# Entry rows split in two, the context's rows moved, and two pieces of the delta stage moved behind the last inversion level

## The chip, the cores and the metric

The kernel runs on one core of one Trainium2 chip. The metric is the device time of one execution in microseconds (us); the time before is the median of three runs. Engines are named as in the profile: PE is TensorE (its weight loads are PEld), DVE is VectorE, ACT is ScalarE, POOL is GpSimd, SP is SyncE, which here only issues DMAs.

## The reference

Two blocks run in sequence over 256 rows of width 1024, all in float32. The parts that the change touches:

```python
# first block, layer 0
xn   = rmsnorm(x, a_norm)
proj = xn @ w_in                                   # q, k, v | z | b_raw, a_raw (16 columns)
qkv  = silu(causal_dwconv(proj[..., :3072], conv_w))
q, k = l2norm(q heads) * 128**-0.5, l2norm(k heads)
beta = sigmoid(b_raw)
g    = -exp(A_log) * softplus(a_raw + dt_bias)     # the gates
o    = chunk_gated_delta_rule(q, k, v, beta, g)    # a triangular solve per chunk, then a scan
h    = x + (rmsnorm(o, out_norm_w) * silu(z)) @ w_out
h    = h + conv_ffn(rmsnorm(h, f_norm[0]))
# layer 1: chunk attention, then a second conv_ffn (up1, down1)
# second block
hc   = modulate(rmsnorm(ctx, norm1_g), csh1, csc1) # the context's rows, needed by win_pe
mod  = silu(c) @ w_mod + b_mod                     # the modulation sums
```

## The kernel before, in words

Every matrix product in float32 is made of three products on parts: ACT copies a weight unit of 512 KB (`raw`, a ring of four) into a rounded high part `wH`, DVE subtracts it and leaves the low part `wL`, and PE adds high by high, high by low and low by high (`three`, lines 568 to 570). `wH` and `wL` are rings of four units (SPLIT). `hi` and `lo` are these two steps; `ahead(.., c)` does them for units c + 4 and c + 5. The SP queue issues the weights' DMAs in one fixed order and waits only for a free slot of `raw`. All engines run fixed, hand-written orders and meet at counting semaphores.

**Entry** (L1135 to L1147, L1658 to L1668, L1785 to L1804, L2662 to L2674). `x` comes in with one DMA of 1 MB ahead of the constants, the table of columns and the first weights; the conditioning rows (`gate1`, `gate2`) and two smaller tables are issued at the same time on the POOL and ACT queues. ACT squares the rows, DVE and POOL make the inverse root, DVE scales both row tiles, PE turns them (`turn_rows`, 16 transposes), ACT and DVE make the high and low parts `xH` and `xL`. PE then multiplies x with the 16 gate columns (`baH`, `baL`, 24 products into 16 rows), waits for DVE to copy them out and turns them, before it begins `qkv`. The chain of small operations of the gates (`gates`, `gates_act`) follows at once on DVE and ACT.

**qkv** has twelve blocks of 48 products of 256 columns. Per block ACT copies the bank out (`stage`), makes two units' high parts and later a SiLU; DVE does the convolution (2 scalings, 6 multiply-adds of 256) and two units' low parts.

**Delta stage** (`delta_front_pe`, `delta_pe`, and their counterparts). The front builds the decay matrices and the 8x8 inverses by DVE, while PE does the four z blocks, products of k with k, and the turning of v and k to token rows (`to_tok`, six groups of four heads; ACT copies them out, POOL multiplies some by row factors). After the last z block PE sums the squares of the queries (`query_sums`, 32 instructions that move 32 columns each) and multiplies k with q (`products(g, 0)`). Four levels of the inversion follow (LEVELS; the last is `final`), each of a product, a turn and a product on PE with masks and additions on DVE and copies on ACT; DVE slips modulation sums (`mod_sums`, L1958) in between. Then the scan's products (`heads`).

**Context rows.** In `up1` (22 blocks of the second feed-forward layer), after its head of two blocks, PE turns the context's rows, and ACT and DVE scale them and split them into `xcH`, `xcL` (`scaled`, with the buffer `xvc`), which only `win_pe` reads, after `down1`. POOL may fetch further modulation weights only when that is over, since their ring lies on `xvc`.

Of the kernel before, what the change touches and what calls it, by code (L numbers as in the profile page):

```python
# [111 lines left out]
STAT = {n: i for i, n in enumerate(("a", "f0", "kv", "f1", "ctx", "x2", "n1", "n2", "fin"))}  # L112
# [11 lines left out]
TAPS = {"up0": 0, "up1": 44}  # L124
DOWN_TURN_BANKS = (4, 6, 5, 7)
# [9 lines left out]
TOK_HEAD = [(16, 0), (20, 0), (8, 0), (12, 0), (16, 1), (20, 1)]  # L135
TOK_BANK = (4, 5, 6, 7, 6, 7)
# [70 lines left out]
def build(nc, a, out):  # L207
    with ExitStack() as ctx:
# [70 lines left out]
        hf, = place(16, ("hf", [P, TT, D]))  # L279
        zL, = place(0, ("zL", [P, KD, SEQ], F32R))  # L280
# [49 lines left out]
        x_in = sem("x_in")  # L330
# [157 lines left out]
        def _(sp):  # L488
# [45 lines left out]
            sp.dma_start(h[:], a["x"].rearrange("o (t p) d -> p (o t) d", p=P)).then_inc(x_in, 16)  # L534
            sp.dma_start(cst[:], a["consts"]).then_inc(consts_in, 16)
            sp.dma_start(cols[:], a["cols"]).then_inc(consts_in, 16)
# [26 lines left out]
        def _(pe):  # L563
# [38 lines left out]
            def feature_major(name, x, between=None, n=None):  # L602

                def body(i, j):
                    if name in r_order and j == 3:
                        pe.wait_ge(r_done, r_order.index(name) + 1)
# [11 lines left out]
                turns(pe, BLOCKS[name][1], body, between=between)  # L618
# [29 lines left out]
            def down(name, count):  # L648
# [11 lines left out]
                turns(pe, count - 2, body)  # L660
# [34 lines left out]
            def turn_rows(n, rows=xn):  # L695

                for t in range(TT):
                    pe.wait_ge(xn_done, 2 * NORMED[n] + t + 1)
                    for k in range(KD):
                        o = (k % 2) * SEQ + t * P  # L700
                        tr = nc.tensor.transpose(ps[AUX + k // 2][:, o:o + P], rows[:, t, k * P:(k + 1) * P], ident)  # L701
                        if t == 1 and k % 2:
                            tr.then_inc(turned, 1)
# [11 lines left out]

            def delta_front_pe():

                def query_sums():

                    pe.wait_ge(q_sq, 1)  # L720
                    pe.wait_ge(tok_act, 6)
                    for t in range(TT):
                        for n in range(8):
                            o = (8 * t + n) * 32
                            last = mm(ps[7][:, o:o + 32], tok[:, t, n], K_["ones"][:, 0:32], start=True, stop=True)
                    last.then_inc(q_ss, 1)

                def row(g):
                    pe.wait_ge(dg_pool, g + 1)
                    mm(ps[AUX + g][:], K_["ones"], dG[g].rearrange("p a b -> p (a b)"),  # L730
                       start=True, stop=True).then_inc(row_pe, 1)

                def to_tok(q):

                    if q < 4:
                        pe.wait_ge(mt_act, q + 1)
                    else:
                        pe.wait_ge(tok_act, q - 1)
                    f0, t = TOK_HEAD[q]
                    for f in range(4):  # L740
                        tr = nc.tensor.transpose(ps[TOK_BANK[q]][:, f * P:(f + 1) * P],
                                                 feat[:, f0 + f, t * P:(t + 1) * P], ident)
                    tr.then_inc(tok_pe, 1)
# [42 lines left out]
                to_tok(4)  # L786
                to_tok(5)
                z(3)
                query_sums()
                pe.wait_ge(dbl_dve, 4)  # L790
                pe.wait_ge(exp_act, 4)
                for g in range(4):
                    if g == 3:
                        pe.wait_ge(q_eps, 1)
# [7 lines left out]
            def delta_pe():  # L802
# [30 lines left out]
                def heads(bank, lhs, rhs, needs=None):  # L833
                    for hb in range(2):
# [12 lines left out]
                heads(4, lambda n: feat[:, 8 + n, P:2 * P], lambda n: T_[:, n], lambda hb: pe.wait_ge(scan_act, 3 + hb))  # L847
                heads(0, lambda n: feat[:, n, P:2 * P], lambda n: T_[:, n])
# [290 lines left out]
            for k in range(KD):  # L1139
                last = three(ps[AUX][0:16, 0:SEQ], [baH[:, k], baL[:, k]], [y[:, k] for y in X], k == 0, k == KD - 1)  # L1140
            last.then_inc(ba_done, 1)
            pe.wait_ge(ba_rows, 1)
            for t in range(TT):
                last = nc.tensor.transpose(ps[AUX + 1][:, 16 * t:16 * t + 16], stage[0:16, 0, 0, t * P:(t + 1) * P],
                                           ident[0:16, 0:16])
            last.then_inc(ba_done, 1)
            feature_major("qkv", X, between=gate_sums)  # L1147
# [13 lines left out]
            feature_major("up1", Y, n="f1", between=lambda: turn_rows("ctx", ctx_in))  # L1161
            ready("ctx")
            down("down1", F_TILES)
# [18 lines left out]
        def _(act):  # L1182
# [82 lines left out]
            def staging(name, func=ACT.Copy, after=None, between=None, before=None, before_last=None):  # L1265
# [1655 lines left out]
```

## Time and profile before

| what | value |
|---|---|
| median of three runs | 1102.48 us (1100.16 to 1104.35) |
| the profiled execution's own time | 1103.81 us |
| its span, first to last instruction | 1102.0 us |
| mean granted clock of PE | 0.983 |
| PE busy | 1035.4 us (94%) |
| DVE busy | 860.3 us (78%) |
| ACT busy | 586.5 us (53%) |
| POOL busy | 93.4 us (8%) |
| DMA | 193.26 MB, mean 175 GB/s |

Busy time is summed per engine over one execution; the profiled execution's own time holds 1.8 us more than the span, which begins with the first instruction and ends with the last. A granted clock of 1.00 is 2.4 GHz and 0.50 is 1.2 GHz.

### The profile page before, as it was taken

The page shows a single profiled execution, that of the slowest core. Times are in us where ns is not written, and L with a number is a line of the kernel's source. Part 1 is how long each engine was busy: PE and PEld are TensorE (multiplying, and loading weights), DVE is VectorE, ACT ScalarE, POOL GpSimd, SP SyncE. Part 2 cuts the span into 40 slices and gives each one's busy share as a digit, 9 for nine tenths or more (in the row PEclk, how much of TensorE's full clock was granted, in tenths as well). Part 3 has the DMA queues.
Part 4 walks back from the last instruction along what each step waited for, and adds up shares of the span by engine and source line. Part 5 has one row for each costly group of instructions (what it writes and reads, how often), then busy time and mean ns, then how long its engine had stood idle before and what let it go on. Part 6 is the DMA issues. An engine that isn't in the chain of part 4 may idle for free.

```text
span 1102.0 us, 20435 instructions
## 1 busy us (share of the span) xinstructions
PE 1035.4 (94%) x7432; PEld 951.1 (86%) x7432; DVE 860.3 (78%) x1548; ACT 586.5 (53%) x993; POOL 93.4 (8%) x108
## 2 busy tenths in 40 slices
PE   3999999899999999999999999999999879999995
PEld 2998998799999889978999998888767579998884
DVE  3899988778989888875799899777787765557765
ACT  3556613356666546475776665456444444445552
POOL 0102422100000010000000000001100100000001
PEclk9999999899999999999999999999999998999998
DMA  8567243178766795934777667734312045676860
GB/s 246 134 177 226 77 135 115 61 230 231 204 191 190 247 294 168 308 110 155 207 218 202 194 200 273 251 97 150 116 58 72 24 116 174 192 202 220 281 229 38
DMA packets 216943, 193.26 MB, mean 175 GB/s; under 512 B 6896, under 2 KB 194416, under 8 KB 216752
## 3 DMA queue, kind: packets, MB, share of 16 engines
q1 hardware_dynamic: 206832, 159.24, 47.9%
q0 software_dynamic: 8864, 33.05, 8.9%
q8 instruction: 38, 0.62, 0.2%
q10 hardware_dynamic: 1184, 0.14, 0.1%
q14 instruction: 25, 0.20, 0.1%
HBM read 191.35 MB, written 1.06 MB: 175 GB/s over the span
## 4 chain that ended last, share of the span: by engine, by line
PE 76%; DVE 12%; issue 5%; ACT 3%; DMA 2%; POOL 1%; SPq 0%; POOLq 0%; DVEq 0%; ACTq 0%
PE ps L568 23%; PE ps L569 23%; PE ps L570 23%; DVE cv L1958 2%; DVE wL L1936 2%; DMA raw<-in_a_w_in 1%; DMA raw<-in_f_w_up 1%; ACT wH L1193 1%; PE ps L839 1%; PE ps L1029 1%; PE ps L701 1%; PE ps L1007 1%; ACT p_b L1451 0%; PE ps L749 0%; DVE U_ L2221 0%
## 5 line engine op out<-in xcount | busy, mean ns | idle before, releaser
L1193 ACT ACTIVATE wH<-raw 128x1024 fp32r<-128x1024 f32 x298 | 310.2, 1059 | 220.8 <-PE ps L570 190.7
L1936 DVE TENSOR_TENSOR wL<-raw,wH 128x1024 fp32r<-128x1024 f32 x298 | 355.8, 1219 | 71.4 <-ACT wH L1193 69.8
L568 PE MATMUL ps<-yH,wH 128*128 128x256 f32 x704 | 195.2, 277 | 1.2 <-DVE wL L1936 1.2
L569 PE MATMUL ps<-yL,wH 128*128 128x256 f32 x704 | 194.4, 276 | 0.0
L570 PE MATMUL ps<-yH,wL 128*128 128x256 f32 x704 | 194.4, 276 | 0.0
L568 PE MATMUL ps<-xH,wH 128*128 128x256 f32 x512 | 143.4, 280 | 2.1 <-DVE xL L1936 1.4
L569 PE MATMUL ps<-xL,wH 128*128 128x256 f32 x512 | 143.0, 279 | 0.0
L570 PE MATMUL ps<-xH,wL 128*128 128x256 f32 x512 | 142.9, 279 | 0.0
L568 PEld LDWEIGHTS ps<-yH,wH 128*128 128x128 f32 x704 | 132.2, 188 | 1.5 <-DVE wL L1936 1.4
L569 PEld LDWEIGHTS ps<-yL,wH 128*128 128x128 f32 x704 | 132.2, 188 | 0.1
L570 PEld LDWEIGHTS ps<-yH,wL 128*128 128x128 f32 x704 | 132.1, 188 | 0.0
L568 PE MATMUL ps<-wH,aH 128*128 128x512 f32 x304 | 118.4, 390 | 0.0
L569 PE MATMUL ps<-wL,aH 128*128 128x512 f32 x304 | 118.3, 389 | 0.0
L570 PE MATMUL ps<-wH,aL 128*128 128x512 f32 x304 | 118.3, 389 | 0.0
L568 PEld LDWEIGHTS ps<-xH,wH 128*128 128x128 f32 x512 | 97.5, 191 | 2.7 <-issue 1.8
L568 PE MATMUL ps<-wH,xH 128*128 128x256 f32 (+1 forms) x304 | 95.8, 315 | 1.8 <-DVE xL L1936 1.0
L570 PEld LDWEIGHTS ps<-xH,wL 128*128 128x128 f32 x512 | 97.1, 190 | 0.0
L569 PEld LDWEIGHTS ps<-xL,wH 128*128 128x128 f32 x512 | 97.0, 189 | 0.0
L570 PE MATMUL ps<-wH,xL 128*128 128x256 f32 (+1 forms) x304 | 93.5, 308 | 0.0
L569 PE MATMUL ps<-wL,xH 128*128 128x256 f32 (+1 forms) x304 | 93.4, 307 | 0.0
L1794 POOL DMA_DIRECT2D modw<-in_w_mod_t x48 | 26.5, 553 | 567.3 <-DVE modc L1958 513.1
L2757 DVE SCALAR_TENSOR_TENSOR cv<-stage,cols,cv 128x254 f32<-128x254 f32 (+1 forms) x176 | 73.2, 476 | 0.2
(410 smaller groups left out, 1914.2 us busy)
## 6 DMA issues: line engine op xcount, KB each, us to landing
raw<-in_f_w_up SPq DMA_DIRECT2D x88, 512.0 KB, 4.9
raw<-in_w_ff SPq DMA_DIRECT2D x64, 512.0 KB, 4.3
modw<-in_w_mod_t POOLq DMA_DIRECT2D x48, 512.0 KB, 4.8
raw<-in_f_w_down SPq DMA_DIRECT2D x44, 512.0 KB, 4.4
raw<-in_a_w_in SPq DMA_DIRECT2D x32, 512.0 KB, 4.9
raw<-in_w_in SPq DMA_DIRECT2D x22, 512.0 KB, 4.2
raw<-in_w_kv SPq DMA_DIRECT2D x16, 512.0 KB, 4.8
raw<-in_a_w_out SPq DMA_DIRECT2D x8, 512.0 KB, 3.4
```

The costliest lines, as they stand in the source:

```text
L568: mm(o, l[0], r[0], start=first, stop=False, skip_group_check=check)
L569: mm(o, l[0], r[1], start=False, stop=False, skip_group_check=check)
L570: return mm(o, l[1], r[0], start=False, stop=last, skip_group_check=check)
L701: tr = nc.tensor.transpose(ps[AUX + k // 2][:, o:o + P], rows[:, t, k * P:(k + 1) * P], ident)
L839: last = mm(ps[bank + hb][:, x * P:(x + 1) * P], lhs(n), rhs(n), start=True, stop=True)
L1007: mm(ps[ATT_PAIR[s][t]][:], aqT[64 * s:64 * s + 64, j, t * P:(t + 1) * P], akT[64 * s:64 * s + 64], start=True, stop=True).then_inc(s_pe, 1)
L1029: last = mm(ps[ATT_PAIR[s][0]][r:r + 64, 0:SEQ], v, apT[s][:, k], start=k == 0, stop=k == 3)
L1193: fn(wH[:, c % SPLIT], raw[:, c % RAW], ACT.Copy).then_inc(hi_done, 1)
L1794: pool.dma_start(mod_tile(m), a["w_mod_t"][m * P:(m + 1) * P, :]).then_inc(mod_in[m % MOD_RING], 16)
L1936: return tt(o, x, hi.bitcast(F32), ALU.subtract)
L1958: nc.vector.tensor_tensor_reduce(o, w, (gate1, gate2)[v][:], 1.0, 0.0, ALU.mult, ALU.add, modc[:, m, v:v + 1]).then_inc(mod_used, 1)
L2757: c = stt(o[:, d:], x[:, 0:SEQ - d], w, o[:, d:], ALU.mult, ALU.add)
```

## The change: what it does

**Entry.** x comes in as two DMAs of 512 KB, each with its own semaphore; the identity (64 KB of the constants) and the columns are issued first on the ACT queue; the gate columns `baw`, `rows_a`, the rest of the constants and the conditioning rows are issued on POOL's queue after the second inverse root. Squares, inverse root and scaling are done per row tile. The gate product moves into `qkv` ahead of its block 3 and its turning behind that block, the gate chain on DVE into blocks 4, 6 and 7, that of ACT behind the SiLUs of blocks 4 and 5, the running sums of the gates ahead of the last block. `qkv` is written out on ACT and DVE, and its first block uses each pair of `xH`, `xL` as it comes (after both of its weight units).

**Delta stage.** The order of the turns is v, v, v, v, k, k. The two of k and `query_sums` leave the front; they come behind the last level, into banks 1, 2 and 0. Eight of the sums (row tile 0) come ahead of the scan's first products and eight behind them. DVE's two modulation sums inside the last level come later, POOL multiplies k after z.

**Context.** Turning and scaling move from `up1` to `down1`, after its fourth tile, with banks 0 to 3 and a buffer of their own (`xvd`); POOL's wait for the context is dropped.

```diff
-TOK_HEAD = [(16, 0), (20, 0), (8, 0), (12, 0), (16, 1), (20, 1)]
-TOK_BANK = (4, 5, 6, 7, 6, 7)
+TOK_HEAD = [(16, 0), (20, 0), (16, 1), (20, 1), (8, 0), (12, 0)]
+TOK_BANK = (4, 5, 6, 7, 1, 2)
+GATES_AT = (4, 6, 7)
 # SP
-            sp.dma_start(h[:], a["x"].rearrange("o (t p) d -> p (o t) d", p=P)).then_inc(x_in, 16)
-            sp.dma_start(cst[:], a["consts"]).then_inc(consts_in, 16)
-            sp.dma_start(cols[:], a["cols"]).then_inc(cols_in, 16)
+            for t in range(TT):
+                sp.dma_start(h[:, t], a["x"][0, t * P:(t + 1) * P, :]).then_inc(x_in[t], 16)
 # PE, delta front and scan
                 small_rows()
-                to_tok(4)
-                to_tok(5)
                 z(3)
-                query_sums()
                 pe.wait_ge(dbl_dve, 4)
                 pe.wait_ge(exp_act, 4)
+                pe.wait_ge(tok_act, 4)
...
+                to_tok(4)
+                to_tok(5)
+                query_sums(0)
                 pe.wait_ge(dbl_dve, 4 + 8 * len(LEVELS))
                 pe.wait_ge(scan_pool, 1)
                 heads(4, lambda n: U_[:, n], lambda n: tok[:, 0, 16 + n])
-                pe.wait_ge(scan_pool, 2)
+                query_sums(1)
+                pe.wait_ge(scan_pool, 5)
                 heads(6, lambda n: tok[:, 0, 8 + n], lambda n: P_[:, n], ...)
 # PE, entry
-            pe.wait_ge(consts_in, 48)
+            pe.wait_ge(ident_in, 16)
             turn_rows("a")
-            ready("a")
-            pe.wait_ge(c_ready, 1)
-            for k in range(KD): ...                      # the gate product
+            def beta_product(j):
+                if j == 3:
+                    pe.wait_ge(c_ready, 1)
+                    for k in range(KD): ...              # the gate product
-            feature_major("qkv", X, between=gate_sums)
+            feature_major("qkv", X, n="a", between=beta_turn, ahead_of=beta_product, before_last=gate_sums)
-            feature_major("up1", Y, n="f1", between=lambda: turn_rows("ctx", ctx_in))
+            feature_major("up1", Y, n="f1")
+            def context_turned():
+                pe.wait_ge(bank_free, BANK["win"])
+                turn_rows("ctx", ctx_in, 0)
+            down("down1", F_TILES, between=context_turned)
 # ACT
+            act.dma_start(cst[:, 0:P], a["consts"][:, 0:P]).then_inc(ident_in, 16)
+            act.dma_start(cols[:], a["cols"]).then_inc(cols_in, 16)
+            def gates_behind(i, j):
+                silu_a(i, j)
+                if j in (4, 5):
+                    gates_act(j - 4)                     # part 1 waits for DVE's g_dve 3
 # DVE, inversion levels
-                    mod_sums(2)
+                    if not final:
+                        mod_sums(2)
...
                 mod_sums(4)
+                dve.wait_ge(q_ss, 2)
+                ts(q_floor, ps[0]..., EPS, HK * EPS, ALU.add, ALU.mult).then_inc(q_eps, 1)
+                mod_sums(2)
 # DVE, qkv
+                    if j in GATES_AT:
+                        gates(GATES_AT.index(j))         # ahead of free(name, i, j) of blocks 4, 6, 7
```

## Rows read from the trace of the kernel before

**Rows 1.** The page's chain that ended last: share of the span by engine.
```profile
PE 76%; DVE 12%; issue 5%; ACT 3%; DMA 2%; POOL 1%; SPq 0%; POOLq 0%; DVEq 0%; ACTq 0%
```

**Rows 2.** DMA view of 0 to 40 us: GB/s in 1 us slices; an issue with its landing.
```profile
GB/s 0 5 46 106 176 354 401 419 412 410 390 349 305 280 280 290 289 291 259 216 301 169 1 48 172 335 302 301 293 121 1 16 0 0 0 0 0 0 0 0
...
baw<-in_a_w_in ACTq DMA_DIRECT2D x1, 64.0 KB, 14.0
```

**Rows 3.** Timeline of the entry: start, duration (us), instructions, and idle time before.
```profile
8.66 1.06 ACT L1316 ACTIVATE xn<-h 128x1024 f32<-128x1024 f32 x1 [5.68 <-DMA h<-in_x]
...
11.97 1.42 DVE L1983 TENSOR_SCALAR xn<-h,rstd 128x1024 f32<-128x1024 f32 x2 [0.84 <-POOL rstd L1775]
...
14.01 3.68 PE L701 MATMUL ps<-cst,xn 128*128 128x128 f32 x16 [14.01 <-DMA cols<-in_cols]
...
15.88 1.06 ACT L1193 ACTIVATE wH<-raw 128x1024 fp32r<-128x1024 f32 x1 [0.28 <-DMA raw<-in_a_w_in]
16.84 3.00 ACT L1326 ACTIVATE xH<-ps,cols 128x256 fp32r<-128x256 f32 x8
...
18.11 3.22 DVE L1991 SCALAR_TENSOR_TENSOR xL<-ps,cols,xH 128x256 fp32r<-128x256 f32 x8
...
26.27 0.41 PE L570 MATMUL ps<-xH,baL 128*16 128x256 f32 x1
...
27.41 0.39 PE L568 MATMUL ps<-xH,wH 128*128 128x256 f32 x1
```

**Rows 4.** Timeline of the gate chain, first and last on DVE, ACT and POOL.
```profile
27.52 0.19 DVE L2130 COPY sm<-ps 128x32 f32<-128x32 f32 x1 [0.39 <-PE ps L1144]
...
28.61 1.28 ACT L1357 ACT_TABLE_LOAD   x1
...
31.16 0.17 DVE L2152 SCALAR_TENSOR_TENSOR sm<-sm 128x16 f32<-128x16 f32 x1
...
31.49 4.09 POOL L1818 TENSOR_TENSOR zs<-cst,sm 128x512 f32<-128x512 f32 x4 [19.55 <-DVE sm L2152]
```

**Rows 5.** DVE's timeline in qkv: block 0's scalings, then all of block 2.
```profile
33.81 1.92 DVE L2712 TENSOR_SCALAR cv<-stage,cols 128x256 f32<-128x256 f32 x2 [2.47 <-ACT stage L1275]
...
45.87 0.62 DVE L2712 TENSOR_SCALAR cv<-stage,cols 128x256 f32<-128x256 f32 x2 [0.34 <-ACT stage L1275]
46.40 2.45 DVE L2715 SCALAR_TENSOR_TENSOR cv<-stage,cols,cv 128x255 f32<-128x255 f32 x6
48.76 2.35 DVE L1936 TENSOR_TENSOR wL<-raw,wH 128x1024 fp32r<-128x1024 f32 x2
```

**Rows 6.** DVE's and PE's timelines in the delta front and at its end.
```profile
133.71 2.50 DVE L2215 TENSOR_TENSOR T_<-b,cst 128x512 f32<-128x512 f32 x4
...
129.39 1.04 PE L741 MATMUL ps<-cst,feat 128*128 128x128 f32 x8
135.92 3.65 PE L725 MATMUL ps<-cst,tok 128*128 128x32 f32 x32
139.41 5.45 PE L749 MATMUL ps<-feat 128*128 128x128 f32 x32
```

**Rows 7.** Busy time by stretch, one slice: PE, PEld, DVE, ACT, POOL, PEclk, DMA.
```profile
141.00:142.00 1.00, 1.00 (x7) 1.00 (x6) 0.45 (x1) 0.00 (x0) 0.00 (x0) 0.50 0.90 308
```

**Rows 8.** Timelines behind the last level: DVE's additions, PE's first scan products.
```profile
181.71 1.41 DVE L2266 TENSOR_TENSOR U_<-U_,ps 128x256 f32<-128x256 f32 x4
...
183.17 3.23 PE L839 MATMUL ps<-tok,U_ 128*128 128x128 f32 x16 [2.58 <-DVE U_ L2266]
186.19 2.45 PE L839 MATMUL ps<-feat,tok 128*128 128x128 f32 x16
```

**Rows 9.** Timelines in up1 (PE, DVE) and down1 (DVE).
```profile
550.07 1.97 PE L701 MATMUL ps<-cst,ctx_in 128*128 128x128 f32 x16 [1.27 <-DVE ctx_in L2765]
...
557.79 1.88 DVE L1936 TENSOR_TENSOR xcL<-xvc,xcH 128x512 fp32r<-128x512 f32 x3
...
689.39 1.23 DVE L1936 TENSOR_TENSOR wL<-raw,wH 128x1024 fp32r<-128x1024 f32 x1 [1.16 <-ACT wH L1193]
```

More of the change, by code:

```diff
@@ L327, in build @@
         ps = [ctx.enter_context(nc.psum_tensor(f"ps{b}", [P, 512], F32)) for b in range(8)]
-        x_in = sem("x_in")
+        x_in = [sem(f"x_in{t}") for t in range(TT)]
+        ident_in = sem("ident_in")
+        cols_in = sem("cols_in")
+        first_sq = sem("first_sq")
+        first_ms = sem("first_ms")
+        first_root = sem("first_root")
         consts_in = sem("consts_in")
@@ L659, in body @@
                     done.then_inc(unit_done, 1)
-                turns(pe, count - 2, body)
+                turns(pe, count - 2, body, between=between)
                 def last_tiles(j, t, c, w, last):
@@ L693, in turn_added, with turn_rows @@
                     turn_pair(b, AUX + b)
-            def turn_rows(n, rows=xn):
+            def turn_rows(n, rows=xn, first=AUX):
                 for t in range(TT):
@@ L1263, in projected, with staging @@
                     ahead(0, U(name) + 2 * j)
-            def staging(name, func=ACT.Copy, after=None, between=None, before=None, before_last=None):
+            def staging(name, func=ACT.Copy, after=None, before=None, before_last=None, unrolled=False):
                 def body(i, j):
@@ L1278, in body @@
                         after(i, j)
-                turns(act, BLOCKS[name][1], body, between=between, before_last=before_last)
+                if unrolled:
+                    for j in range(BLOCKS[name][1]):
+                        if j == BLOCKS[name][1] - 1:
+                            before_last()
+                        body(0, j)
+                else:
+                    turns(act, BLOCKS[name][1], body, before_last=before_last)
             def made(name, m):
@@ L1306, in down @@
                 made(name, count - 1)
-                turns(act, count - SPLIT, body)
+                if context:
+                    for j in range(count - SPLIT):
+                        body(0, j)
+                        if j == 3:
+                            context()
+                else:
+                    turns(act, count - SPLIT, body)
                 for j in range(count - SPLIT, count - 2):
@@ L1411, in delta_front_act @@
                 turned(3)
-                for q in range(6):
+                for q in range(4):
                     tok_rows(q)
@@ L1669, in _ @@
             hi(0, 0, 3)
-            gates_act()
+            act.wait_ge(early_in, 16)
+            st.put(fn(baH[:], baw[:], ACT.Copy))
             def silu_a(i, j):
@@ L2016, in first_tiles, with down @@
                 return parts
-            def down(name, count, gate=None):
+            def down(name, count, gate=None, context=None):
                 def body(i, j):
@@ L2029, in down @@
                         body(0, j)
+                        if context and j == 3:
+                            context()
                         if name == "ff2" and j == 18:
@@ L2659, in table @@
                 return tb[:, o:o + n] if t is None else tb[:, o + t * n // 2:o + (t + 1) * n // 2]
-            dve.wait_ge(x_in, 16)
-            normed("a", h)
-            dve.wait_ge(act_s, 1)
-            rest(baL[:], baw[:], baH[:]).then_inc(c_ready, 1)
+            for t in range(TT):
+                c = slice(t, t + 1)
+                dve.wait_ge(first_sq, t + 1)
+                ts(msq[:, c], ssq[:, c], 1.0 / D, EPS, ALU.mult, ALU.add).then_inc(first_ms, 1)
+                dve.wait_ge(first_root, t + 1)
+                ts(xn[:, t], h[:, t], rstd[:, c], None, ALU.mult).then_inc(xn_done, 1)
             lo(0, 0, 0)
+            dve.wait_ge(cols_in, 16)
             scaled("a", "a", lambda k: col("a_norm", k), None, xH, xL)
@@ L2719, in body @@
                                 marks[f] = st.put(c)
-                return body, 2 * taps - 1
-            body, each = conv("qkv", A_TAPS, QKV_TILES, lambda m, f: m * 2 + f)
-            blocks("qkv", body, each, between=gate_sums)
+                return body
+            body = conv("qkv", A_TAPS, QKV_TILES, lambda m, f: m * 2 + f)
+            for j in range(BLOCKS["qkv"][1]):
+                if j == BLOCKS["qkv"][1] - 1:
+                    gate_sums()
+                body(0, j)
+                ahead(0, U("qkv") + 2 * j)
             delta_front()
```

192 lines of the change are left out of this document (108 added, 84 removed).

## The prediction, made before the changed kernel was built or timed

> **What bounds the kernel now.** I read the page's chain that ended last first: PE holds 76% of it, DVE 12% [rows 1], so time is won only where PE waits for the chain of another engine, or runs at its lower clock, and an instruction taken from DVE or ACT alone brings nothing. So I went through the timeline at the three places that the change touches and looked for PE's idle time (the bracket behind a row) and for its pace.
>
> Entry: PE's first products start at 21.33 us, when `xL` is complete (18.11 + 3.22), and the first of qkv at 27.41 [rows 3]. In between stand 24 gate products, at 0.21 us each (the last starts at 26.27), and 0.7 us in which DVE copies and PE turns. In qkv 256 columns take 0.118 us (48 products in the 5.65 us of a block, below), so PE is at the lower of its two levels until about 26.7. What held `xL` up was ACT's first weight unit, which landed only at 15.88 [rows 3]: 3.4 MB were asked for ahead of it or with it.
>
> Delta front: PE and DVE reach 136 us together. DVE's last write of T_ ends at 136.2, and PE begins `query_sums` at 135.9 and `products(g, 0)` at 139.4, which take 5.45 us instead of the 3.65 that the 32 sums before them took [rows 6], since the granted clock is 0.50 there [rows 7].
>
> Behind the last level PE idles 2.58 us for `U_`, whose additions DVE begins only at 181.71, behind two modulation sums, and then needs 3.0 us for its first 16 products (183.17 to 186.19) [rows 8]. In up1 PE idles 1.27 us for the context's rows [rows 9].
>
> **The change, part by part.** The sum is made against the profiled execution: 1103.81 us, span 1102.0. The median is 1.33 us below it, and I take the saving off the median.
>
> *Entry, up to the first product of qkv.* The slices of rows 2 add up to 0.69 MB by 6 us, 1.09 by 7, 1.51 by 8, 1.92 by 9. With only x, the identity (0.06 MB) and the columns (0.28 MB) ahead of the weights, the first half of x lands at about 6.2, the second at 7.7 (it was 8.66), the first weight unit at 9.0. Row tile 0: square 1.2 to 7.4, then the inverse root and the scaling, which took 2.5 us for two tiles (squares done 10.9, rows done 13.4 [rows 3]) and take 1.9 for one: 9.35. Tile 1: its square ends at 8.9, DVE is free at 9.35, rows done 11.15. Transposes at 0.23 us [rows 3]: 9.4 to 11.2 and 11.2 to 13.0. `xH` (3.0 us) runs from 11.8, with the first pair turned, to 14.85; ACT's second weight unit to 15.9. DVE: first low part 11.15 to 12.35, `xL` (3.2 us) 12.7 to 15.9, second low part to 17.1. The first block waits for two units, so PE starts at 17.15: 10.25 us earlier. From this go: 2.3 us, because qkv now runs its first 24 products or so at the low pace (24 x (0.213 - 0.118)); 2.8 us for the gate products at the high pace (24 x 0.118) and 0.3 for the turn. Back comes 0.4: block 0's scalings took 1.92 us beside POOL's products where 0.62 is normal [rows 5], 1.3 late with 0.9 to spare. Net 5.2.
>
> *What the gates now cost in qkv.* Before, the chain ran from 27.52 to 31.33 on DVE while DVE waited for block 0 [rows 4]: free. In qkv a block of DVE is 0.62 + 2.45 + 2.35 less overlap, with 0.34 idle, 5.65 in all [rows 5]; behind a block's end the copy takes 0.6, the convolution 3.0, the first low part 1.15, which leaves 0.9 us until PE needs that unit. Part 0 (0.85 us, block 4) fits. On ACT the exponentials behind SiLU 4 bring a table load (1.28 [rows 4]) and about 0.5 of work: the copy of block 5 is 0.65 late, still fits. Behind SiLU 5 ACT waits for DVE's part 1, which comes after block 5's low parts, 6.9 us behind that block's end; the queued copy of block 6 is 2.1 late and PE stalls 1.1. Part 2 (nine operations, 2 us) stands ahead of block 7's convolution on a DVE that is already late: 1.8 more. Its last operation starts POOL's four products (4.09 us [rows 4]) beside that convolution; beside them the first scalings lost 1.3 us before, and I take 1.1. Together 4.0. Ends: 0, if DVE's slack takes it all, and 7.0, if DVE loses POOL's full 4.1. I take 4.0, by the one row that shows the two side by side. Entry and qkv: 5.2 - 4.0 = 1.2 (from -1.8 to 5.2).
>
> ScalarE's table loads by the Trainium skill: row 28.61 shows 1.28 us, and the next activation follows at once. The Trainium skill (ScalarE: Activation LUTs, What ACT_TABLE_LOAD costs) adds a drain of about 1.4 us to each switch. The change adds three switches; by the page, as an estimate, two of them would bring 2.8 us more of lateness and entry and qkv would come out at -1.6. The trace speaks against it.
>
> *Delta front.* Without `query_sums` and the two turns of k, PE has z(3) done 0.9 earlier, at 135.1, and waits for T_ until 136.2; the products start 3.3 us earlier (139.5 less 136.2). They follow 5.5 us of full products and 1 us of idle time instead of 32 small ones, so I take them at the sums' pace per instruction, 3.5 us instead of 5.3: 1.8. Together 5.1. DVE must not be next: one low part (1.2) to 137.4, four multiplications of 0.6 by 140.5, three low parts to 144.1, and the level's masks are wanted at 145.1. What is late next is T_ itself. Ends: 3.3, if the clock still falls, and 5.4, if T_ comes earlier because POOL's product collides elsewhere.
>
> *Behind the last level.* PE gets 8 transposes (0.9) and 8 sums, 16 instructions at 0.11 (1.75): 2.65 us in the 2.58 of idle time. `U_` is ready 2 us sooner, but PE is not free for it. The first scan products begin as before; warm they take 1.8 instead of 3.0, then the second 16 instructions take 1.75, and the next products, which took 2.3 (186.19 to 188.48) on a clock just coming back, take 1.8. 5.35 against 5.3: zero. POOL's product of k (1.9) waits for two copies of ACT, is done 3.5 us behind the level and wanted 6.2 behind it. Ends: -3, if the clock falls there as before, and 0.5.
>
> *Context.* The wait of 1.27 goes; the 1.97 of transposes is paid in down1 as it was in up1. In down1 DVE gets 4.4 us of scaling, where it idles 1.16 every second tile of 2.7 [rows 9], and the parts are made up to four tiles ahead: hidden. POOL's modulation fetches start 10 us sooner and compete with up1's weights: hidden too, as four units are ahead. 1.3 (from -1 to 1.5).
>
> Sum: 1.2 + 5.1 + 0 + 1.3 = 7.6 us. 1102.48 - 7.6 = 1094.9 us.
>
> **The rivals.**
>
> A, qkv takes the gates without a stall, as DVE's idle 0.34 per block and the ring of four units absorb them. For: PE had only one stall in qkv before. Against: 0.9 us of reserve per block. 4.0 more: 1090.9.
>
> B, the clock. The sums at 32 columns are what stood before the fall to 0.50 [rows 6, 7]; now 32 of these instructions stand between the last level and the scan. If PE falls to its lower level there, heads are 3.0 us slower: 1097.9. For: the fall at 139.5 came right behind such sums. Against: they come in halves, with full products around them.
>
> C, qkv stalls more: DVE and POOL exclude each other for all of POOL's 4.1 us. 3.0 more: 1097.9. The scalings of 1.92 speak for a loss, their multiply-adds at 2.45 against more. The Trainium skill (SBUF — State Buffer, on the pair of ports that DVE and GpSimd share) has this as an exclusive lock, held for a whole instruction, that a DVE instruction with two SBUF inputs needs as well. By that the multiply-adds would wait too, which is this rival's time.
>
> D, slower. `baw` is 1024 small packets, took 14.0 us to land [rows 2] and is now asked for at about 10.4, behind the second root; ACT waits for it ahead of block 0's copy. If it lands as before, at 24.4, block 0 ends just then (25.2): free. Each us beyond 25.2 stops qkv for a us. The whole gain is gone at 32.8, 22 us behind the issue; with the weights' DMAs on the same engines that can be. At 40: 1102.5 + 7 = 1109.7.
>
> E, the halves of x bring nothing, because the DMA engines share their rate and both land near 8.7, with the weight unit at 12: PE starts 2 us later than I say, 1096.9.
>
> **How the numbers follow.** Below 1097.0 and above 1108.0 lies what a measurement can tell from no change (0.5%, 5.5 us). Forecast 0.52 (its own range 1092 to 1097), A 0.14, B 0.11, C 0.11, D 0.06, E 0.06. Faster: nine tenths of the forecast, A, half of E and a sixth of B and C: 0.67; slower: most of D and what I have not seen, 0.06; the same: 0.27. Range 1089.5 to 1100.
>
> **What would show it.** Right: the first product of qkv near 17 us; block 0 ends near 25; PE idles 1 to 2 us ahead of the blocks 8 and 9, for `wL`; `products(g, 0)` 3.5 us long at clock 1.00 with about 1 us of idle time ahead; no idle time behind the last level; none in up1 at the context. Wrong: a first product at 20 or later; PE idle for `wL` in qkv over 6 us, or none; clock 0.50 in the scan's first products; a wait of ACT for `baw` beyond block 0; PE waiting for `aL` or `wL` after the context's turns in down1.

## The result, and the profile after

| | before | changed |
|---|---|---|
| median, runs interleaved on one chip (22 each) | 1102.41 us | 1099.16 us |
| lowest and highest | 1099.25 to 1109.57 | 1096.16 to 1104.36 |
| the profiled execution's own time | 1103.81 us | 1101.97 us |
| its span | 1102.0 us | 1100.2 us |

The ratio is 0.997 with a 95% interval of 0.9957 to 0.9984: 3.3 us faster (1.8 to 4.7), where 7.6 were forecast. Two later comparisons of the same kernel gave 0.9959 (0.9933 to 0.9984) and 0.9963 (0.9941 to 0.9986). The direction and the range held, but more than half of the gain is missing.

The page's chain that ended last, changed kernel; it answers to [rows 1]. DVE holds 15% of it where it held 12%.

```profile
PE 76%; DVE 15%; issue 4%; ACT 3%; DMA 1%; POOL 1%; POOLq 0%; ACTq 0%; DVEq 0%; SPq 0%
```

**The entry** of the changed kernel in its timeline (start, duration, instructions, idle time before), against [rows 3].

```profile
4.76 1.06 ACT L1695 ACTIVATE xn<-h 128x1024 f32<-128x1024 f32 x1 [1.81 <-DMA h<-in_x]
...
6.60 1.06 ACT L1695 ACTIVATE xn<-h 128x1024 f32<-128x1024 f32 x1 [0.69 <-DMA h<-in_x]
8.63 1.06 ACT L1209 ACTIVATE wH<-raw 128x1024 fp32r<-128x1024 f32 x1 [0.89 <-DMA raw<-in_a_w_in]
...
15.63 0.55 PE L574 MATMUL ps<-xH,wH 128*128 128x256 f32 x1 [4.25 <-DVE wL L1981]
...
24.81 0.62 DVE L2786 TENSOR_SCALAR cv<-stage,cols 128x256 f32<-128x256 f32 x2 [6.81 <-ACT stage L1291]
```

PE starts on qkv at 15.63 instead of 27.41, 11.8 us earlier (10.25 forecast), and DVE has block 0 at 24.81 instead of 33.81: 9.0 earlier, as the first block runs at the lower clock.

**qkv**, the timelines of DVE, POOL and PE around its blocks 7 to 9, and DVE's last convolution. In [rows 5] the same two lines of a block take 0.62 and 2.45.

```profile
69.51 1.44 DVE L2786 TENSOR_SCALAR cv<-stage,cols 128x256 f32<-128x256 f32 x2
70.88 4.80 DVE L2789 SCALAR_TENSOR_TENSOR cv<-stage,cols,cv 128x255 f32<-128x255 f32 x6
...
69.77 4.44 POOL L1861 TENSOR_TENSOR zs<-cst,sm 128x512 f32<-128x512 f32 x4 [57.79 <-DVE sm L2211]
...
66.82 0.36 PE L574 MATMUL ps<-xH,wH 128*128 128x256 f32 x1 [0.93 <-DVE wL L1981]
...
76.95 0.55 PE L574 MATMUL ps<-xH,wH 128*128 128x256 f32 x1 [4.25 <-ACT stage L1291]
...
97.75 0.62 DVE L2786 TENSOR_SCALAR cv<-stage,cols 128x256 f32<-128x256 f32 x2 [0.60 <-ACT stage L1291]
```

Beside POOL's four products DVE's convolution of block 7 takes 6.24 us instead of 3.07, and PE stands 1.2 us ahead of block 8 and 4.5 ahead of block 9. These two are taken from one start to the next; the brackets, 0.93 and 4.25, begin at the modelled end of the product before. The stretches behind that (columns: PE, PEld, DVE, ACT, POOL busy with instruction counts, PEclk, DMA share, GB/s):

```profile
75.00:77.00 2.00, 0.05 (x1) 0.08 (x1) 2.00 (x4) 1.29 (x3) 0.37 (x1) 0.80 0.00 0
77.00:79.00 2.00, 2.00 (x9) 2.00 (x10) 2.00 (x4) 1.72 (x2) 1.69 (x4) 0.50 0.43 104
79.00:81.00 2.00, 2.00 (x12) 2.00 (x11) 2.00 (x6) 0.00 (x0) 0.00 (x0) 0.50 0.97 316
81.00:83.00 2.00, 2.00 (x11) 2.00 (x11) 2.00 (x3) 0.63 (x1) 0.00 (x0) 0.50 1.07 401
83.00:85.00 2.00, 2.00 (x20) 2.00 (x19) 0.50 (x1) 0.00 (x0) 0.00 (x0) 0.99 1.03 351
```

The clock falls while PE stands, at about 76.2, and comes back at about 83.0. PE works some 6 us at 0.50, which costs half of that, 3.0 us. At 97.75 only 0.24 us is left of the 9.0 (97.99 in the profile of before).

**Delta stage**, PE's timeline, against [rows 6] and [rows 8]:

```profile
135.62 3.84 PE L755 MATMUL ps<-feat 128*128 128x128 f32 x32 [0.62 <-DVE T_ L2274]
139.29 3.68 PE L818 MATMUL ps<-T_,MT 128*128 128x64 f32 x32
...
175.49 1.04 PE L738 MATMUL ps<-cst,feat 128*128 128x128 f32 x8
176.37 1.87 PE L729 MATMUL ps<-cst,tok 128*128 128x32 f32 x16
178.07 2.03 PE L841 MATMUL ps<-tok,U_ 128*128 128x128 f32 x16
179.94 1.87 PE L729 MATMUL ps<-cst,tok 128*128 128x32 f32 x16
181.65 2.03 PE L841 MATMUL ps<-feat,tok 128*128 128x128 f32 x16
```

The products of k with q take 3.84 instead of 5.45 and wait 0.62 for T_. The first level starts at 139.29 instead of 144.69, 5.4 us earlier, of which 0.24 came in from qkv. Behind the last level PE has no idle time, and the second group of scan products starts 4.5 earlier (186.19 to 181.65). In up1 the 1.27 us of [rows 9] are gone and nothing has come in their place.

So the changed kernel is 5 us ahead at 200 us, and the span is only 1.8 us shorter: 3 us vanish in the long loops of products behind it, although the context's gain lies there too. That and the missing gain of the entry were what the experiments had to explain.

### The profile page after: what moved, and what is told of

It is laid out like the page before. It is cut to its first block, busy times and chain, and to the rows that moved or that the text cites. A ratio compares the mean times of both kernels' runs of the same rounds, so it can differ in the third digit from the quotient of the medians.

```text
span 1100.2 us, 20255 instructions
## 1 busy us (share of the span) xinstructions
PE 1037.9 (94%) x7432; PEld 954.6 (87%) x7432; DVE 863.1 (78%) x1549; ACT 590.3 (54%) x996; POOL 96.7 (9%) x112
## 4 chain that ended last, share of the span: by engine, by line
PE 76%; DVE 15%; issue 4%; ACT 3%; DMA 1%; POOL 1%; POOLq 0%; ACTq 0%; DVEq 0%; SPq 0%
PE ps L574 23%; PE ps L576 23%; PE ps L575 23%; DVE wL L1981 2%; DVE cv L2003 2%; DVE cv L2789 1%; DMA raw<-in_f_w_up 1%; PE ps L709 1%; PE ps L1036 1%; ACT wH L1209 1%; PE ps L1014 1%; PE ps L841 1%; ACT p_b L1484 0%; DVE U_ L2280 0%; PE ps L887 0%
```

## The experiments

### The three parts alone, and the changed kernel once more

The entry's, the delta stage's and the context's part of the diff, each applied alone to the kernel before, five rounds each, on one chip with the changed kernel.

Entry alone:

> The kernel before with the entry's part of the change alone (halves of x, gates inside qkv). Theory (the stall at block 9 and the low clock behind it eat the earlier start): first product of qkv near 15.6 us instead of 27.4, PE idle over 4 us ahead of block 9, granted clock 0.50 for some 7 us behind it, and DVE's convolution(11) begins at 97.7 against 98.0 before: gain 0.3 us (-1 to 1.5). Rival (my forecast's sum was right and the loss lies elsewhere): gain 1.2 or more with no 0.50 behind block 9.

Delta stage alone:

> The kernel before with the delta stage's part alone (query sums and k's turns behind the last level). Theory: 5.0 us gained by the scan's first products, and kept to the end: 5 us faster than before (4 to 6). Rival (the gain is given back later, by PE's pace in the long loops): 5 us at the scan, but only 1 to 3 at the end, with up0's products at 0.1178 us where before has 0.1133.

Context alone:

> The kernel before with the context's part alone (its turns moved from up1 into down1). Theory: the 1.27 us wait in up1 goes and nothing takes its place: 1.3 us gained (0 to 1.5). Rival: down1 pays it back, 0 or slower.

The changed kernel again:

> The changed kernel unaltered, once more. Theory (PE's two paces at full clock, 0.1133 and 0.1178 us for a 128x256 product, come anew with each execution): the profile shows another pattern of paces over the long loops than the first profile did, and the ratio stays at 0.997. Rival (the pattern belongs to the kernel): up0 runs at 0.1178 us again, as in the first profile. If the three parts add up, the gains of the three kernels above sum to that of this one.

| kernel | median | ratio to before | 95% interval |
|---|---|---|---|
| entry alone | 1105.38 us | 1.0025 | 0.9993 to 1.0058 |
| delta stage alone | 1097.19 us | 0.9959 | 0.9929 to 0.9990 |
| context alone | 1102.71 us | 0.9988 | 0.9964 to 1.0013 |
| changed kernel | 1099.16 us | 0.9959 | 0.9933 to 0.9984 |
| before, beside them | 1101.89 us | | |

The delta stage alone brings about what the whole change brings. The context brings 1.3 us by its middle value (its interval reaches from 4.0 us faster to 1.4 slower). The entry, by its middle value, costs 2.8 us (from 0.8 us faster to 6.4 slower). Its profile has what was expected of it: PE stands 4.5 us ahead of block 9 (76.27), and the granted clock is 0.50 for 6.8 us around that. But the time is worse than its row at 98 us says, which is 1.5 us earlier than in the profile of before (96.49 against 97.99).

The kernel with the delta stage and the context, without the entry:

> The changed kernel without the entry's part: delta stage and context alone. Theory (the entry's part costs 2 to 3 us, the delta stage gives 5 and the context 1): 1096.5, so faster than the changed kernel by 2 to 3 us, up0 at 0.1133. Rival (the three parts add up to the change with the entry near zero): 1099, as the changed kernel.

It took 1097.48 us where before took 1103.57 in the same call: 0.9945 (0.9920 to 0.9970), faster than all three values of the whole change. These come from other comparisons on other chips, and the intervals overlap; the middle values say that the entry takes back 1.5 to 2.8 us.

### What stops qkv: POOL's products twice, and the gates early

The changed kernel with POOL's four products issued twice:

```diff
-            for g in range(4):
-                ptt(dG[g], ..., ALU.mult).then_inc(dg_pool, 1)
+            for again in (0, 1):
+                for g in range(4):
+                    ptt(dG[g], ..., ALU.mult).then_inc(dg_pool if again else dg_once, 1)
+                if not again:
+                    pool.wait_ge(dg_once, 4)
```

> The changed kernel with POOL's four gate products issued twice, 4.4 us more of POOL beside DVE in the blocks 7 and 8 of qkv; nothing else waits for them before the delta stage. Theory (DVE and POOL exclude each other on the SBUF port): DVE's convolutions lose another 3 to 4 us, and PE's idle time ahead of the blocks 9 and 10 grows from 4.5 to about 8 us. Rival (the stall comes from the gates' part 2 on DVE and from the low part that queues behind ACT): the stall stays at 4.5 us.

Its timelines at the same place:

```profile
68.48 1.45 DVE L2790 TENSOR_SCALAR cv<-stage,cols 128x256 f32<-128x256 f32 x2
69.84 7.14 DVE L2793 SCALAR_TENSOR_TENSOR cv<-stage,cols,cv 128x255 f32<-128x255 f32 x6
76.91 3.19 DVE L1985 TENSOR_TENSOR wL<-raw,wH 128x1024 fp32r<-128x1024 f32 x2
...
68.74 9.14 POOL L1863 TENSOR_TENSOR zs<-cst,sm 128x512 f32<-128x512 f32 x8 [56.85 <-DVE sm L2215]
...
79.11 0.55 PE L575 MATMUL ps<-xH,wH 128*128 128x256 f32 x1 [7.64 <-DVE wL L1985]
```

4.7 us more of POOL make DVE's convolution 2.3 us longer (3 to 4 were expected), the low parts behind it 0.8 longer (3.19 for 2.35), and PE's idle time 3.4 longer. So the stall grows with the time that the two engines work beside each other. The gates' small operations hold a part of it all the same: in the changed kernel ACT's copy of block 7 is ready at 66.8, and DVE, which first ends the low parts and part 2 of the gates, begins the convolution at 69.51, 2.7 us later. The time was 1101.22 us, 0.9975 (0.9947 to 1.0003).

The other way round: the changed kernel with the gates taken out of qkv. `baw` and `rows_a` are fetched first on POOL's queue, the 24 gate products run ahead of block 0, pair by pair as xL comes, the turn comes inside block 0, and DVE and ACT do the whole gate chain while PE is in block 0. (The running sums of the gates come ahead of block 4.)

```diff
+            pe.wait_ge(c_ready, 1)
+            for k in range(KD):
+                if k % 2 == 0:
+                    pe.wait_ge(x_ready, READY["a"] + k // 2 + 1)
+                last = three(ps[AUX][0:16, 0:SEQ], [baH[:, k], baL[:, k]], [y[:, k] for y in X], k == 0, k == KD - 1)
...
-            feature_major("qkv", X, n="a", between=beta_turn, ahead_of=beta_product, before_last=gate_sums)
+            feature_major("qkv", X, n="a", between=sums, behind_first=beta_turn)
...
+            for part in range(3):
+                gates(part)
             lo(0, 0, 3)
```

> The changed kernel with the gates taken out of qkv again: their weights fetched first on POOL's queue, their 24 products one pair at a time as xL comes, the turn inside block 0, and DVE's and ACT's gate work ahead of block 0's end. Theory (what ate the early start was DVE's convolution of block 7 beside POOL's four products, and the clock that fell behind the stall): first product of qkv near 16, no idle time over 0.5 us and no clock of 0.50 in qkv behind block 0, DVE's convolution(11) at 90 to 92 instead of 97.1 to 97.8, whole kernel 5 to 7 us faster than the changed one: near 1093. Rival (the weight stream sets the pace of qkv): PE waits for weight units instead, convolution(11) at 95 or later, 1097 to 1099.

It took 1092.76 us where before took 1103.57: 0.9901 (0.9873 to 0.9928). Its timeline, with one stretch of the view by stretch:

```profile
25.83 1.66 DVE L2781 TENSOR_SCALAR cv<-stage,cols 128x256 f32<-128x256 f32 x2 [0.44 <-ACT stage L1293]
27.41 4.01 DVE L2784 SCALAR_TENSOR_TENSOR cv<-stage,cols,cv 128x255 f32<-128x255 f32 x6
...
24.44 5.13 POOL L1861 TENSOR_TENSOR zs<-cst,sm 128x512 f32<-128x512 f32 x4 [13.14 <-DVE sm L2211]
...
32.62 0.47 PE L574 MATMUL ps<-xH,wH 128*128 128x256 f32 x1 [1.80 <-DVE wL L1981]
...
34.00:36.00 2.00, 2.00 (x11) 2.00 (x11) 2.00 (x6) 0.47 (x1) 0.00 (x0) 0.50 0.97 238
...
90.80 0.62 DVE L2781 TENSOR_SCALAR cv<-stage,cols 128x256 f32<-128x256 f32 x2 [0.71 <-ACT stage L1293]
```

DVE's last convolution of qkv starts at 90.80, as expected, 6.95 us earlier than in the changed kernel's profile. The rival (the weight stream) is out. The expectation missed one thing: the collision had only moved. It now meets the convolution of block 0, DVE loses 2.6 us, PE stands 1.8 by its bracket (2.1 from start to start), and the granted clock is 0.50 behind it for 3.4 us (1.7 lost). In the second profile of this kernel DVE loses 3.1 us, PE stands 3.1 by its bracket, and the clock is again 0.50 for 3.4 us. The first product of qkv was later than expected too (18.74), since the 24 gate products ahead of it take 5.1 us at the lower clock (13.66 to 18.74).

### The same, with POOL's products spread

```diff
             for g in range(4):
+                pool.wait_ge(unstaged, 2 * g + 1)
                 ptt(dG[g], ...)
```

> The kernel with the early gates, and POOL's four gate products one at a time, behind the convolutions 0, 2, 4 and 6. Theory (one product costs DVE some 0.7 us, which the reserve of a block takes): the stall of 1.80 us ahead of block 1 and the low clock behind it (1.7 us) go, DVE's convolution(11) at 87.5 instead of 90.8, 1089.5. Rival (DVE has no reserve, its idle time per block is 0.2 us): the same 2.6 us are lost in four smaller stalls, convolution(11) at 90, 1092.

> The kernel with the early gates unaltered, once more, beside the one above. Rival and theory of PE's two paces: if they belong to the kernel, the products from 900 to 1000 us run at 0.1178 us again and up0 and up1 at 0.1133; if they come anew with each execution, another pattern. Time 1092.8.

> The kernel with early gates and POOL's products spread, unaltered, once more. If up0's pace goes with the kernel: 0.1178 us again from 240 to 340 us, and 1090 to 1091. If it comes anew with each execution: 0.1133 is as likely, and the profiled run then ends 4 us earlier than the first profile (1094.3).

The timeline of POOL and DVE, kernel with spread products:

```profile
28.84 3.00 POOL L1862 TENSOR_TENSOR zs<-cst,sm 128x512 f32<-128x512 f32 x1 [18.12 <-DVE cv L2785]
...
31.12 1.13 DVE L2782 TENSOR_SCALAR cv<-stage,cols 128x256 f32<-128x256 f32 x2 [0.19 <-ACT stage L1293]
32.17 2.44 DVE L2785 SCALAR_TENSOR_TENSOR cv<-stage,cols,cv 128x255 f32<-128x255 f32 x6
...
87.78 0.62 DVE L2782 TENSOR_SCALAR cv<-stage,cols 128x256 f32<-128x256 f32 x2 [0.71 <-ACT stage L1293]
```

A product now costs DVE 0.5 us (1.13 for 0.62), PE has no stall in qkv and, once its clock has risen in block 0, no stretch at 0.50 there, and the last convolution starts at 87.78 (87.48 in the second profile), as expected to 0.3 us. Timed, it took 1090.88 us, 0.9878 (0.9849 to 0.9907), and 1086.01 us, 0.9839 (0.9806 to 0.9873); the kernel with early gates next to the first of these took 1090.63 us, 0.9897 (0.9859 to 0.9935). The 3 us more that it wins in qkv did not show in the first of these comparisons, where the one profile taken had the slow pace of the next section, and did in the second. Both versions beat both kernels, the spread one by its two ratios by 13 to 18 us of before.

### PE's pace: does it belong to the kernel?

In up0 the products of 256 columns follow each other at one of two paces, both at granted clock 1.00. It is read from PE's instruction count in a stretch. First two profiles of one and the same kernel (spread products), then the changed kernel's first and third:

```profile
280.00:300.00 20.00, 20.00 (x172) 20.00 (x172) 16.88 (x30) 11.65 (x17) 0.00 (x0) 1.00 0.65 190
```

```profile
280.00:300.00 20.00, 20.00 (x179) 20.00 (x178) 18.32 (x30) 13.19 (x20) 0.00 (x0) 1.00 0.63 181
```

```profile
280.00:300.00 20.00, 20.00 (x172) 20.00 (x171) 16.88 (x28) 12.66 (x19) 0.00 (x0) 1.00 0.66 190
```

```profile
280.00:300.00 20.00, 20.00 (x179) 20.00 (x179) 18.30 (x31) 12.78 (x19) 0.00 (x0) 1.00 0.64 184
```

172 records in 20 us are 0.1178 us a product (mean distance of the starts; the count also holds the two or three products that reach into the stretch from before it), 179 are 0.1133. Most changes of the pace come at an idle time of PE, at a distance of 0.2 us or more between two starts, or where the granted clock changes; a few come in an unbroken row, where products with other tensors begin (34.65 in the second profile of the entry alone, 440.84 in that of before). In between it can hold for a loop of 100 us and more; over up0 the slow one costs 4 us. After six profiles it looked as if it went with the kernel: slow in up0 in the changed kernel (twice) and with the entry alone, fast in before and with each of the other two parts alone. So it was tested, first by laying the code otherwise (PE's last four blocks of qkv written out, same instructions in the same order), then by profiling kernels again.

```diff
-            feature_major("qkv", X, between=gate_sums)
+            feature_major("qkv", X, between=gate_sums, before_last=lambda: None)
```

> The kernel before with PE's last four blocks of qkv written out instead of in the loop; the same instructions run in the same order, only where the code behind them lies is another, as it is in every kernel with the entry's part. Theory (PE's pace in up0, 0.1133 or 0.1178 us a product, is set by how the code lies): up0 runs at 0.1178 from 250 us on, and the kernel is about 4 us slower than before. Rival (the pace is set by the moment at which PE comes out of a stall, anew each time): up0 at 0.1133 as in three profiles without the entry's part, and the time is that of before.

> The kernel before with PE's last four blocks of qkv written out, once more. If the pace belongs to the kernel, up1 (540 to 660 us) runs at 0.1178 us a product again, alone of all kernels, and up0 at 0.1133; if it comes anew with each execution, up1 is at 0.1133 as in the nine other profiles.

> The kernel before unaltered, once more. If the pace belongs to the kernel: up0, up1 and the products of 920 to 1000 us at 0.1133 again; if not, at least one of the three at 0.1178.

> The changed kernel unaltered, a third profile, timed on the same chip as the one above. If up0's pace goes with the kernel: 0.1178 a third time; if it comes anew, 0.1133 with an even chance. Ratio to the kernel before 0.996 to 0.997.

> The kernel before with the entry's part alone, a second profile. If up0's pace goes with the kernel: 0.1178; if it comes anew, 0.1133 with an even chance.

The written-out kernel ran up0 at the fast pace and took 1104.19 us, 1.0003 (0.9980 to 1.0027): the way the code lies was not it. Its up1 was slow in the first profile and fast in the second; the kernel before had up1 fast in its first profile and slow in its second. The entry alone was slow in up0 again, but the changed kernel's third profile was fast there, and so was the second of the spread version. So the pace varies between executions of one kernel. What sets it was not found. It explains the 3 us that vanished between 200 us and the end of the changed kernel's first profile: its up0 takes 3.9 us longer than that of before, and the stage from k to wo_b 1.1 longer, against 1.5 less in up1 and down1 together. It is a part of the 8 us and more by which runs of one kernel differ: the two profiles of the spread version have spans of 1094.3 and 1084.1 us, with the first slow in up0 and from 920 to 980 us.

That the pace is not fixed for a kernel does not mean that the kernel has no part in it. Up0 was slow in five of the six profiles with the gates inside qkv (changed kernel 2 of 3, entry alone 2 of 2, POOL's products twice 1 of 1), in one of the four with early gates, and in none of the eight without the entry's part. If the kernel played no part, the five slow ones among the 14 profiles of the first and last group would all fall into the group of six in 3 of 1000 cases. So it is not excluded that the entry's part makes the slow pace likelier, at 4 us each time; no run tested this.

### What a second profile of before shows

The 18 profiles together give each stage with and without a part. "Front" is from DVE's last convolution of qkv to PE's first product of the first inversion level, "scan" from there to the first product of wo_a.

| profile | last convolution | front | scan | up0 | span |
|---|---|---|---|---|---|
| before | 97.99 | 46.70 | 60.63 | 0.1133 | 1102.0 |
| before, second | 95.92 | 44.88 | 60.60 | 0.1133 | 1100.8 |
| before, tail written out, twice | 95.04, 95.62 | 44.87, 45.06 | 60.51, 60.64 | 0.1133 | 1099.4, 1097.2 |
| context alone | 96.15 | 46.69 | 60.64 | 0.1133 | 1100.7 |
| entry alone, twice | 96.49, 97.32 | 45.09, 46.72 | 60.71, 60.66 | 0.1178 | 1101.9, 1105.4 |
| delta alone | 97.94 | 41.53 | 61.07 | 0.1133 | 1095.2 |
| delta and context | 95.62 | 41.50 | 61.05 | 0.1133 | 1093.4 |
| changed, three times | 97.75, 97.11, 97.28 | 41.54, 41.54, 41.52 | 61.09, 61.09, 61.06 | 0.1178, 0.1178, 0.1133 | 1100.2, 1099.3, 1093.2 |
| early gates, twice | 90.80, 90.12 | 41.52, 41.51 | 61.06, 61.06 | 0.1133 | 1090.9, 1088.8 |
| spread, twice | 87.78, 87.48 | 42.23, 41.51 | 61.06, 61.07 | 0.1178, 0.1133 | 1094.3, 1084.1 |

The remaining two (POOL's products twice, the wide sums below) are left out of the table and used where named. The 42.23 of the spread kernel holds a stretch at 0.50 from 118.0 on, for 3.4 us. The profile that the prediction rests on was not the usual one in two places. Its qkv ended at 97.99, since it ran from 40 to 100 us at the slow pace; the eight profiles without the entry's part (95.57 with the wide sums below is the eighth) start the last convolution at 96.2 on average, the five with the change's entry at 97.2. So the entry's part, by these averages, does not end qkv 0.24 us earlier but 1.0 us later. (The single values of the eight spread over 2.9 us and those of the five over 1.3, so the 1.0 is good to some 0.5 only.) And the granted clock of 0.50 in the delta front [rows 7] is there in three of seven profiles with the sums in their old place and absent in four. PE's timeline of the second profile of before, against [rows 6]:

```profile
133.66 3.65 PE L725 MATMUL ps<-cst,tok 128*128 128x32 f32 x32
137.14 3.82 PE L749 MATMUL ps<-feat 128*128 128x128 f32 x32
```

One more run was to tell what pulls that clock down: the kernel before with each sum over 128 columns.

```diff
-                            o = (8 * t + n) * 32
-                            last = mm(ps[7][:, o:o + 32], tok[:, t, n], K_["ones"][:, 0:32], start=True, stop=True)
+                            o = (8 * t + n) % 4 * 128
+                            last = mm(ps[7][:, o:o + 128], tok[:, t, n], K_["ones"], start=True, stop=True)
```

> The kernel before with its 32 query sums over 128 columns each instead of 32; several sums write the same bank columns, so the queries' scaling is not that of the reference. Theory (the 32 sums at 32 columns pull PE to its lower level): the sums take about as long as before (3.65 us, as a transpose over 128 columns has the same 0.11 us), the granted clock stays 1.00 and the products behind them (L749) take 3.7 us instead of 5.45, so the scan starts 1.8 us earlier. Rival (the fall comes from idle time ahead of them): clock 0.50 and 5.4 us as before.

```profile
133.50 3.73 PE L725 MATMUL ps<-cst,tok 128*128 128x128 f32 x32
137.07 3.74 PE L749 MATMUL ps<-feat 128*128 128x128 f32 x32
```

The clock stayed up, as the theory had it, but it also stays up with the small sums in four profiles, so one profile decides nothing: inconclusive. Of the changed order it can be said that in ten profiles the clock was never 0.50 at the products of k with q, against three of seven; in one of the ten it was 0.50 earlier in the front, at 118.0.

## Why the prediction was right or wrong

**The entry up to qkv: right, low.** The first product came at 15.63 (17.15 forecast), as the halves of x landed 1.1 to 1.4 us before the estimate. Rivals A, D and E are out: qkv did stall, `baw` had landed when ACT wanted it at 15.9, and PE began at 15.63, not 2 us after 17.15. The low clock cost about what was said: PE's start moved by 11.8, DVE's block 0 by 9.0.

**The gates in qkv: the step that failed.** Stall ahead of block 8: 1.2 us (1.1 forecast). Ahead of block 9: 4.5 instead of 2.9. The term is "beside them the first scalings lost 1.3 us before, and I take 1.1" for POOL's four products. In [rows 4, 5] POOL ran until 35.58 and DVE's scalings began at 33.81: the 1.3 us were lost in 1.77 us side by side, so 0.73 per us, and for all of POOL's 4.1 us that is 3.0, not 1.1. The runs have the same rate: 3.17 lost in 4.44 (0.71), 2.60 in the 3.74 us of the early gates (0.70; 3.12 in 4.25 in their second profile, 0.73), 5.52 in 8.24 with the products twice (0.67). So this term was 2 us too small, and the two stalls together came to 5.7 us where 4.0 were forecast. Rival C had nearly the size. Its mechanism held in part: the multiply-adds suffered too, but DVE lost seven tenths of POOL's time and not all of it. One sign came out otherwise: PE was to wait for `wL` ahead of block 9, but its bracket names ACT's copy, which ended at 76.83, just when the low part was done (76.82); both stand behind DVE's late convolution. The Trainium skill (SBUF — State Buffer, Who interferes with whom) calls the pair of ports that DVE and GpSimd share an exclusive lock for a whole instruction, with no sharing. By that, if POOL always came first, the 4.4 us of POOL's products would have been lost here; the trace shows 3.2.

**The clock behind the stall: not in the sum at all, and the largest miss.** The prediction weighed a fall of the clock in the scan (rival B) but not behind a stall that it forecast itself. The clock fell 0.7 to 2.3 us before the end of the 4.5 us of idle time in all five profiles of the changed kernel and of the entry alone and stayed at 0.50 for 6.8 us, of which PE worked through 4.5 to 6.1: a loss of 2.3 to 3.0 us. Where the bracket says 1.8 us (early gates) the stretch is 3.4 us, 1.7 of loss, and no more in that kernel's second profile with 3.1 us; behind the 7.6 us of the doubled products it is 10.2 us; behind the 1.2 us ahead of block 8 the clock stayed up, and where there is no stall (spread products) it is up throughout. The price could be read from the kernel before: behind the 2.58 us of idle time of [rows 8] its clock is 0.50 from 183.8 to 187.2.

```profile
184.00:186.00 2.00, 2.00 (x12) 2.00 (x11) 1.82 (x5) 0.60 (x1) 0.00 (x0) 0.50 0.55 213
```

With the collision this turns the entry's +1.2 into -1.0 by the stage table (and into -1.5 to -2.8 by the middle of the timed ratios).

**The delta front: mechanism right, one term not a property of the kernel.** The forecast was 3.3 for the removed instructions and 1.8 for the clock. The table gives 45.0 less 41.5, so 3.5, when the clock does not fall, and 46.7 less 41.5, 5.2, when it does. Three profiles of seven had the fall: about 4.2 on average instead of 5.1.

**Behind the last level: nearly right.** 0 forecast; the stage from the first level to wo_a is 0.5 us longer in all profiles with the change (61.07 against 60.6 on average). Rival B did not come: in none of the ten profiles with the changed order is the clock 0.50 in the scan's first products.

**Context: right where it can be seen.** The 1.27 us are there in all eight profiles without this part and gone in all ten with it, and in these PE has no new idle time over 0.25 us in up1 or down1. By time alone, 0.9988 (0.9964 to 1.0013), it can't be told from nothing.

By the stages the change is then worth -1.0 + 4.2 - 0.5 + 1.3 = 4.0 us; measured were 3.3, 4.5 and 4.1. The agreement is better than its terms: the first is good to 0.5 us, and up0, which was slow in most profiles with this entry, is left out of the sum. The timed ratios put the entry at -1.5 to -2.8, and whether up0 makes that difference stays open.

That the measured time fell inside the stated range says little for the sum: the range reached from 13.0 us faster to 2.5 us faster, and the early product of qkv, 1.5 us better than forecast, hid a part of the loss.

**Table loads.** The blocks 4 to 6 hold four loads (53.40, 57.61, 59.56 and 64.43), and qkv with the entry three more than before. An activation that has nothing else to wait for follows its load at once (64.43 + 1.28, then 65.73), and the load itself follows at once on what ACT did before. The drain of about 1.4 us that the Trainium skill (ScalarE: Activation LUTs, What ACT_TABLE_LOAD costs) adds to each switch is not in this trace. The two lines of ACT's timeline:

```profile
64.43 1.28 ACT L1708 ACT_TABLE_LOAD   x1
65.73 0.63 ACT L1708 ACTIVATE feat<-cv 128x512 f32<-128x512 f32 x1
```

## What to carry to other kernels

When two engines slow each other in a trace, divide the loss by the time that they ran side by side before carrying it over; a loss without its overlap is not a price. Where you forecast a stall of PE, add what its clock costs behind it: here 2.3 to 3.0 us behind 4.5, 1.7 behind 2.1, none behind 1.2 (from start to start). And before differences of a few us are argued from one profile, take a second one of the same kernel: two of the terms here were marks of the one execution.

## What the runs showed of the hardware that was not expected

- PE has two paces for the same products at granted clock 1.00, 0.1133 and 0.1178 us for 256 columns, each of which can hold for 100 us and more, and not fixed for a kernel: in up0 slow in 6 of 18 profiles, five of them among the six with the gates inside qkv. What sets it stays open.
- POOL's product over 128x512 takes 1.1 us beside DVE's scalings and multiply-adds (4.44 for four), which then lose 0.7 us per us. One that starts just behind the first of two low parts (`wL`) takes 3.0 us itself: the low parts keep their 2.36, and the next scaling loses 0.51 in the 0.72 us that the two still share, 0.7 per us again.
- The low parts do not always keep their time: with the products twice, where POOL is at work when the low parts begin (76.91), they lose 0.84 us in 0.97. What decides which engine gives way stays open.
- How long the clock stays at 0.50 behind a stall did not follow the stall evenly: 3.4 us behind brackets of 1.8 and 3.1 us, 6.8 behind 4.2 (five profiles), 10.2 behind 7.6.
